# A feed-forward block that starts with two plain column blocks before its seven-product steps

### Which function is being tuned?

```python
def _rmsnorm(x, g):
    xf = x * lax.rsqrt(jnp.mean(x * x, axis=-1, keepdims=True) + EPS)
    return xf * g

def _swiglu(h, wg, wu, wd):
    return (jax.nn.silu(h @ wg) * (h @ wu)) @ wd

for l in range(2):                                   # D_MODEL 1024, D_FF 2816
    x = x + 0.5 * _swiglu(_rmsnorm(x, norm_ffn1[l]), ffn1_gate[l], ffn1_up[l], ffn1_down[l])
    x = x + _mix(_rmsnorm(x, norm_mix[l]), ...)      # convolution, pooling, sparse attention
    x = x + 0.5 * _swiglu(_rmsnorm(x, norm_ffn2[l]), ffn2_gate[l], ffn2_up[l], ffn2_down[l])
return _rmsnorm(x, norm_final)                       # and the caches and states
```

### Which lines change?

One more plain block, and another order of the side work.

Block 1 becomes plain as block 0 is, with its own down projection of block 0 behind it, and the seven-product steps are 9 instead of 10, for blocks 2 to 10. In each start of a feed-forward block ScalarE takes the square root and VectorE the reciprocal before the weight and token sums instead of behind them; the token sums, their splits, the first weight sums and the fourth product's operand (h_sum) are placed between the read-outs of the two plain blocks. In every step the low parts of the activations (act_low) are made behind the additions of chunks 4 and 5 instead of 0 and 1, and the wide weight sum's low part behind chunk 3 instead of chunk 2. The loads follow. The diff, cut: renumbered counters and the changed indices of the step are left out.

```diff
-STEP_N = FB - 1
+STEP_N = FB - 2
 T_STEP = len(ORDER) + KC
-T_FFN = 4 + T_STEP * STEP_N + KC
+T_PLAIN = 8 + KC
+T_FFN = T_PLAIN + T_STEP * STEP_N + KC
...
                 rows(0, 0)
-                for c in range(4):
-                    if c % 2 == 0:
-                        hold(sp, "sp", lo_pool, lp + c + 2)
-                    columns(c, (gate, up)[c // 2], 1, c % 2)
+                for i in (1, 2):
+                    for c in range(4):
+                        if c % 2 == 0:
+                            hold(sp, "sp", lo_pool, lp + 4 * (i - 1) + c + 2)
+                        columns(c, (gate, up)[c // 2], i, c % 2)
+                hold(sp, "sp", lo_pool, lp + 9)
+                rows(0, 1)
+                hold(sp, "sp", lo_pool, lp + 10)
+                rows(1, 0)
...
+                def plain_hi(slot, r, free, loads):
+                    act.wait_ge(tiles, free)
+                    act.wait_ge(loaded[r], ffn_loads(l, f, r) + 16 * loads)
+                    act.activation(w_hi[:, slot, :], raws[r], ACT.Copy).then_inc(hi_done, 1)
+
                 g0 = nf * SUMS_FFN
                 first_hi(l, f, 3, slot3_free)
-                raw_high(0, 1, 0, 0, t0, 2)
-                sum_high(0, 0, gate_sums, g0 + 2, t0)
-                sum_high(0, 2, gate_sums, g0 + 3, t0, 1024)
                 root(norm_no(l, ph), 3)
+                plain_hi(4, 0, t0, 2)
+                plain_hi(5, 1, t0, 2)
+                plain_hi(0, 2, t0 + 1, 2)
+                silu_of(0, 0)
+                silu_of(0, 1)
                 act.wait_ge(h_odd, (norm_no(l, ph) + 1) * (KC // 2))
                 for n in (1, 2, 0):
                     act.wait_ge(t_sums, nf * 9 + (1, 5, 9)[n])
                     act.activation(t_hi[:, n, :, :], t_sum[:, n, :, :], ACT.Copy).then_inc(t_hi_done, 1)
-                silu_of(0, 0)
-                silu_of(0, 1)
-                raw_high(0, 4, 0, 1, t0 + 1, 2)
-                sum_high(0, 6, gate_sums, g0 + 4, t0 + 2, src=raws[1][:, 0:512])
-                raw_high(0, 7, 1, 1, t0 + 2, 2)
+                plain_hi(3, 3, t0 + 4, 2)
                 act_high(0, 0, 0)
                 act_high(0, 0, 1)
-                sum_high(0, 5, up_sums, g0 + 2, t0 + 1)
+                plain_hi(4, 4, t0 + 5, 1)
+                plain_hi(5, 4, t0 + 6, 2)
+                silu_of(1, 0)
+                silu_of(1, 1)
+                raw_high(1, 1, 0, 0, t0 + 3, 3)
+                sum_high(1, 0, gate_sums, g0 + 2, t0 + 3)
+                sum_high(1, 2, gate_sums, g0 + 3, t0 + 3, 1024)
+                act_high(1, 1, 0)
+                act_high(1, 1, 1)
                 act.wait_ge(t4_sums, nf * 5 + 5)
                 act.activation(h_hi[:, 0:4, HT:TOK], h_sum[:, 0:4, HT:TOK], ACT.Copy).then_inc(t4_hi_done, 1)
-                sum_high(0, 8, up_sums, g0 + 3, t0 + 3)
-                sum_high(0, 10, up_sums, g0 + 1, t0 + 4)
+                raw_high(1, 4, 0, 1, t0 + 8, 3)
+                sum_high(1, 6, gate_sums, g0 + 4, t0 + T_PLAIN, src=raws[1][:, 0:512])
+                raw_high(1, 7, 1, 1, t0 + T_PLAIN, 3)
+                sum_high(1, 5, up_sums, g0 + 2, t0 + 8)
+                sum_high(1, 8, up_sums, g0 + 3, t0 + T_PLAIN)
+                sum_high(1, 10, up_sums, g0 + 1, t0 + 7)
...
-                def weight_sums(j, odd, free):
+                def weight_sums(j, odd, free, later=()):
                     a11, a12, a21, a22 = (raws[2 + q // 2][:, 512 * (q % 2):512 * (q % 2) + 512] for q in range(4))
                     s1, s2, s3 = (half(w_sum, odd, n) for n in (10, 5, 8))
                     n0 = u0 + 4 * j
                     pool.wait_ge(tiles, free)
                     for slot in (2, 3):
-                        pool.wait_ge(loaded[slot], ffn_loads(l, f, slot) + 16 * (2 + j))
+                        pool.wait_ge(loaded[slot], ffn_loads(l, f, slot) + 16 * (3 + j))
                     pool.tensor_tensor(s1, a21, a22, ALU.add).then_inc(up_sums, 1)
                     pool.wait_ge(up_sums, n0 + 1)
                     pool.tensor_tensor(s2, s1, a11, ALU.subtract).then_inc(up_sums, 1)
+                    for work in later:
+                        work()
                     pool.tensor_tensor(s3, a11, a21, ALU.subtract).then_inc(up_sums, 1)
                     pool.wait_ge(up_sums, n0 + 3)
                     pool.tensor_tensor(a21, a12, s2, ALU.subtract).then_inc(up_sums, 1)
                     first_lo(c)
                 if nf:
                     low_odd(l, 2 * f)
+                def plain_lo(n, slot, r):
+                    pool.wait_ge(hi_done, h0 + n)
+                    pool.tensor_tensor(w_lo[:, slot, :], raws[r], w_hi[:, slot, :].bitcast(F32), ALU.subtract).then_inc(lo_pool, 1)
+
                 first_lo(3)
-                raw_lo(0, 0, 1, 0, 0)
+                plain_lo(5, 4, 0)
+                plain_lo(6, 5, 1)
                 token_lo(1)
                 token_lo(2)
-                raw_lo(0, 0, 4, 0, 1)
-                raw_lo(0, 0, 6, 1, 0)
-                raw_lo(0, 0, 7, 1, 1)
-                weight_sums(0, 0, t0 + 4)
-                pool.wait_ge(t4_hi_done, nf + 1)
-                pool.tensor_tensor(h_lo[:, 0:4, HT:TOK], h_sum[:, 0:4, HT:TOK], h_hi[:, 0:4, HT:TOK].bitcast(F32), ALU.subtract).then_inc(t4_ready, 1)
+                plain_lo(7, 0, 2)
+                plain_lo(8, 3, 3)
+                plain_lo(9, 4, 4)
+                plain_lo(10, 5, 4)
+                raw_lo(0, 1, 1, 0, 0)
+                def second_half():
+                    pool.wait_ge(t4_hi_done, nf + 1)
+                    pool.tensor_tensor(h_lo[:, 0:4, HT:TOK], h_sum[:, 0:4, HT:TOK], h_hi[:, 0:4, HT:TOK].bitcast(F32), ALU.subtract).then_inc(t4_ready, 1)
+                    raw_lo(0, 1, 4, 0, 1)
+                    raw_lo(0, 1, 6, 1, 0)
+                    raw_lo(0, 1, 7, 1, 1)
+
+                weight_sums(0, 1, t0 + 8, (second_half,))
...
                 tok1, tok2 = slice(0, HT), slice(HT, TOK)
+                recip(norm_no(l, ph))
                 dve.wait_ge(scaled, nf * 6 + 4)
                 dve.tensor_tensor(t_sum[:, 0, :, :], normed[:, :, tok2], normed[:, :, tok1], ALU.subtract).then_inc(t_sums, 1)
                 dve.wait_ge(t_sums, nf * 9 + 1)
                 for n, less in ((1, lambda k: t_sum[:, 0, k, :]), (2, lambda k: normed[:, k, tok2])):
                     for k in range(4):
                         dve.scalar_tensor_tensor(t_sum[:, n, k, :], xT[:, 4 + k, tok2], gain(l, ph, 4 + k), less(k), ALU.mult, ALU.subtract).then_inc(t_sums, 1)
-                weight_sums(0, 0, t0)
-                sum_lo(0, 0, 0, gate_sums)
-                sum_lo(0, 0, 2, gate_sums, 1024)
-
-                recip(norm_no(l, ph))
+
+                def gate_out(i, m):
+                    dve.wait_ge(tiles, t0 + 4 * i + 1 + m)
+                    dve.tensor_tensor(halves(silu[:, m, :]), pair(m), halves(rms[:, :]), ALU.mult).then_inc(gr_done, 1)
+
+                def up_out(i, m):
+                    dve.wait_ge(tiles, t0 + 4 * i + 3 + m)
+                    dve.tensor_tensor(halves(gated[:, m, :]), pair(2 + m), halves(rms[:, :]), ALU.mult).then_inc(up_done, 1)
+                    dve.wait_ge(silu_done, s0 + 2 * i + m + 1)
+                    dve.wait_ge(up_done, nf * 4 + 2 * i + m + 1)
+                    dve.tensor_tensor(gated[:, m, :], gated[:, m, :], silu[:, m, :], ALU.mult).then_inc(gu_done, 1)
+
                 dve.wait_ge(rms_done, norm_no(l, ph) + 1)
+                dve.wait_ge(t_sums, nf * 9 + 9)
                 for m in range(2):
-                    dve.wait_ge(tiles, t0 + 1 + m)
-                    dve.tensor_tensor(halves(silu[:, m, :]), pair(m), halves(rms[:, :]), ALU.mult).then_inc(gr_done, 1)
+                    gate_out(0, m)
                 dve.wait_ge(t_hi_done, nf * 3 + 3)
                 dve.tensor_tensor(t_lo[:, 0, :, :], t_sum[:, 0, :, :], t_hi[:, 0, :, :].bitcast(F32), ALU.subtract).then_inc(t_lo_dve, 1)
                 for m in range(2):
-                    dve.wait_ge(tiles, t0 + 3 + m)
-                    dve.tensor_tensor(halves(gated[:, m, :]), pair(2 + m), halves(rms[:, :]), ALU.mult).then_inc(up_done, 1)
-                    dve.wait_ge(silu_done, s0 + m + 1)
-                    dve.wait_ge(up_done, nf * 2 + m + 1)
-                    dve.tensor_tensor(gated[:, m, :], gated[:, m, :], silu[:, m, :], ALU.mult).then_inc(gu_done, 1)
+                    up_out(0, m)
+                for m in range(2):
+                    act_low(0, 0, m)
+                weight_sums(0, 1, t0 + 3)
+                for m in range(2):
+                    gate_out(1, m)
+                sum_lo(0, 1, 0, gate_sums)
+                sum_lo(0, 1, 2, gate_sums, 1024)
+                for m in range(2):
+                    up_out(1, m)
                 dve.wait_ge(t_lo_pool, nf * 2 + 1)
                 for k in range(4):
                     dve.scalar_tensor_tensor(h_sum[:, k, tok2], xT[:, 4 + k, tok1], gain(l, ph, 4 + k), t_hi[:, 1, k, :].bitcast(F32),
```

(145 more changed lines are left out.)

### What does the profiler show before the change?

How to read it: one execution, slowest core, us unless ns; L and a number is a source line. 1 busy time by engine, 2 the same in 40 slices (tenths; PEclk the granted TensorE clock), 3 DMA queues, 4 the chain that set the end, 5 groups by cost and what they waited for, 6 DMA issues and landing times. The chain is left out here.

```text
span 2350.6 us, 50494 instructions
## 1 busy us (share of the span) xinstructions
PE 2215.3 (94%) x18111; PEld 2095.1 (89%) x18111; DVE 1670.3 (71%) x2714; ACT 1006.8 (43%) x1741; POOL 1330.0 (57%) x919
## 2 busy tenths in 40 slices
PE   6899999999998889999979999999999897999998
PEld 6899999889866889999979999988997587999998
DVE  8777777689363678777787778765965618777775
ACT  5443443532453444443454444445226425444444
POOL 3776675356404477666666677633752046766762
PEclk8999999999999999999999999999999998999999
DMA  4434332223677133323223333221228851333221
GB/s 130 113 93 122 103 106 68 65 64 92 225 269 240 42 94 86 101 89 98 86 61 107 96 107 93 85 75 55 84 87 287 274 165 51 94 92 99 88 78 65
DMA packets 329101, 260.53 MB, mean 111 GB/s; under 512 B 30966, under 2 KB 282608, under 8 KB 328944
## 3 DMA queue, kind: packets, MB, share of 16 engines
q1 hardware_dynamic: 326654, 253.55, 36.0%
q0 software_dynamic: 1920, 4.59, 0.5%
q10 hardware_dynamic: 386, 0.58, 0.1%
HBM read 249.88 MB, written 8.85 MB: 110 GB/s over the span
## 5 line engine op out<-in xcount | busy, mean ns | idle before, releaser
L1082 POOL TENSOR_TENSOR w_lo<-raw,w_hi 128x512 fp32r<-128x512 f32 x480 | 682.4, 1450 | 351.1 <-ACT w_hi L732 349.9
L1795 PE MATMUL ps<-h_hi,w_hi 128*128 128x272 f32 x1280 | 370.2, 289 | 34.6 <-DVE u_tmp L1380 34.6
L1054 POOL TENSOR_TENSOR w_lo<-raw,w_hi 128x1024 fp32r<-128x1024 f32 (+1 forms) x72 | 159.2, 2220 | 385.6 <-ACT w_hi L660 382.3
L1795 PE MATMUL ps<-h_hi,w_lo 128*128 128x272 f32 x1280 | 372.8, 291 | 0.0
L1795 PE MATMUL ps<-h_lo,w_hi 128*128 128x272 f32 x1280 | 370.7, 290 | 0.0
L1734 PE MATMUL ps<-act_hi,w_hi 128*128 128x272 f32 x1408 | 298.3, 293 | 21.8 <-DVE xT L1318 14.6
L737 ACT ACTIVATE w_hi<-w_sum 128x512 fp32r<-128x512 f32 (+1 forms) x200 | 138.3, 717 | 415.3 <-POOL w_sum L1098 227.6
L1734 PE MATMUL ps<-h_hi,w_hi 128*128 128x272 f32 x1312 | 268.8, 295 | 32.5 <-ACT rms L707 14.6
L1734 PE MATMUL ps<-act_lo,w_hi 128*128 128x272 f32 x1408 | 291.2, 288 | 0.0
L732 ACT ACTIVATE w_hi<-raw 128x512 fp32r<-128x512 f32 x400 | 241.9, 625 | 112.7 <-PE ps L1795 76.9
L1734 PE MATMUL ps<-act_hi,w_lo 128*128 128x272 f32 x1408 | 288.9, 286 | 0.0
(11 more groups left out here) (297 smaller groups left out, 4673.5 us busy)
## 6 DMA issues: line engine op xcount, KB each, us to landing
raw<-in_ffn_gate SPq DMA_DIRECT2D x88, 512.0 KB, 4.9
raw<-in_ffn_up SPq DMA_DIRECT2D x88, 512.0 KB, 5.1
raw<-in_ffn_down SPq DMA_DIRECT2D x88, 512.0 KB, 3.7
kp<-in_cache_k SPq DMA_DIRECT2D x128, 256.0 KB, 3.7
vp<-in_cache_v SPq DMA_DIRECT2D x128, 256.0 KB, 4.6
raw<-in_w_in SPq DMA_DIRECT2D x48, 512.0 KB, 3.6
raw<-in_w_o SPq DMA_DIRECT2D x16, 512.0 KB, 6.4
kipages<-in_cache_kidx SPq DMA_DIRECT2D x128, 32.0 KB, 2.1
```

The costliest lines, as they stand in the source:

```text
L1054: pool.tensor_tensor(w_lo[:, c % 6, 0:n], raw[:, c % 3, 0:n], w_hi[:, c % 6, 0:n].bitcast(F32), ALU.subtract).then_inc(units_split, 1)
L1082: pool.tensor_tensor(half(w_lo, odd, n), raws[slot][:, 512 * part_:512 * part_ + 512], half(w_hi, odd, n).bitcast(F32), ALU.subtract).then ...
L1795: ins = pe.matmul(part(bank), half(w, odd, n)[:, P * k:P * (k + 1)], b, start=which in '1567' and k == 0 and n_ == 0, stop=k == 3 and n_ = ...
```

### What were the times without the change?

| | |
|---|---|
| time, median of 3 | 2355.5 us (2349.09 to 2355.86) |
| the profiled execution | 2352.42 us, span 2350.6 us |
| granted TensorE clock, mean | 0.981 |
| PE busy | 2215.3 us (94%), 18111 matmuls |
| DVE (VectorE) busy | 1670.3 us (71%) |
| POOL (GpSimd) busy | 1330.0 us (57%) |
| ACT (ScalarE) busy | 1006.8 us (43%) |

### What did the forecast say?

TensorE was taken to bound the kernel. Starts were to save 43 us over four blocks and later low parts in the steps 12 us, 55 us in all, giving 2300 us, range 2281 to 2326.

### Faster or slower?

New time over old: 0.9779, so faster.

The time after is 2301.67 us (median of 4, 2299.95 to 2303.36) against 2354.81 us before: ratio 0.9779, 95% interval 0.9766 to 0.9791, so 53 us less. The profiled execution has a span of 2300.0 us against 2350.6, which is 50.6 us less, at a mean granted clock of 0.989 against 0.981.

The account below looks back on a forecast made before the run.

Parts of the forecast that it names:

- covering the waits in the starts: Feed-forward block starts: root wait and g2's wait for VectorE go under added plain matmuls; 43 us for four blocks.
- the later low parts in the steps: Steps: additions of chunks 0 to 3 come forward, most of TensorE's 14.6 us of xT waits goes; 12 us.
- TensorE was nearly full in the middle and starved at the starts: Feed-forward blocks: TensorE busy 33.53 of 34 us in the middle, 45.31 of 60 us at the start.
- the sum: Block starts: 19.5 us lost, minus 3, 3, 2 and 1; 10.5 to 11 us saved per block.
- the first read-out: Block starts: reciprocal and token sums stand ahead of it, block 1's first tile needs it; new wait about 3 us.
- the first addition behind h_sum: Block starts: h_sum (5.78 us) stands ahead of the first additions of down; new wait about 2 us.
- The lowered clock: Block starts: granted clock of 0.89 costs 4.8 us of the about 19.5 us lost in each start.
- The other side: Before the first step: side work only pushed along, same wait returns, 4 x 3.0 us matmuls added, 2367 us; slower: 0.02.

### Why the prediction of the total was right, and where its terms were not

The change was expected to save 55 us: 43 us by covering the waits in the starts of the four feed-forward blocks, and 12 us by the later low parts in the steps. It saved 53 us, and both causes are real, but each is worth about half of it. That the total came so close is in part luck: 43 us was too much by about 16 us and 12 us too little by about 13 us, and the two errors cancel.

**The main cause of the result, in two halves.** Moving only the low parts of the activations and of the wide weight sum behind later chunks took the old kernel from 2353.3 to 2328.5 us, 25 us, and undoing only that in the new one cost 27 us. The rest, the second plain block with the root first and the side work spread over it, is worth the other half: 24 us without the later low parts (2353.3 to 2329.0 us) and 27 us with them (2328.5 to 2301.7 us). So the halves add up whichever comes first. Within the second half the root's place is worth 17 us once the plain block is there; how much of it would come from spreading the side work without a second plain block was not tried.

**TensorE was nearly full in the middle and starved at the starts: right.** From the square sum to the step of block 2 (the first that both kernels compute by seven products) it took 65.4, 66.4, 62.7 and 66.4 us before and 55.3, 55.3, 54.4 and 54.5 after, though 24 matmuls were added to each. That is 41.5 us, where the sum said 43; but 5 us of it came with the later low parts alone, made in the old kernel, so the cover itself is worth some 36 us here. The expected new waits were 3 us for the first read-out and 2 us for the first addition behind h_sum. The second was there (1.8 us in each feed-forward block, for xT); the first was not: the last tile of block 0 ran on while the reciprocal and the token sums were made, and no wait for the read-out is booked. In its place stood waits of 1.2 us for the gated product and of 0.5 us for low parts of weights.

**The lowered clock: right in its direction.** The sum laid 4.8 us of each start to it; what the clock alone gave back was not separated from the idle time. In these stretches the granted clock was 0.90, 0.90, 0.92 and 0.90 before, and 0.97, 0.97, 1.00 and 1.00 after, where the longest wait is 1.8 us. These are mixtures of 1.2 and 2.4 GHz. In the second start before, TensorE stood idle for 8.7 us until 830.96 us, and from 826.0 to 835.5 us its granted clock was 0.50; from 836.0 us to the end of that start it was 1.00:

```profile
826.00:835.50 9.50, 4.54 (x20) 4.54 (x21) 7.76 (x11) 5.99 (x11) 7.35 (x5) 0.50 0.01 2
836.00:862.80 26.80, 25.29 (x196) 24.51 (x195) 20.69 (x27) 9.87 (x17) 19.24 (x13) 1.00 0.41 119
```

The Trainium skill, TensorE: Matmul & The Clock Gate, Part 1, says that the gate has only these two levels and that activity is what releases the lower one. The trace agrees: the clock was low behind the idle time and back at 1.00 with the work.

**Missed: the first seven-product step gives back 9.8 us.** The sum ended where this step begins, and held nothing for it. It takes 36.8, 36.2, 35.6 and 36.3 us after, against 33.9, 33.9, 33.9 and 33.4 before. Its high and low parts cannot all be made ahead: halves 6 and 7 and the third up-weight sum go into slots that hold the weights of the down projection just ahead, so they wait for its last chunk. GpSimd in that start (start us, us, line, work):

```profile
1965.29 2.53 POOL L1145 TENSOR_TENSOR h_lo<-h_sum,h_hi 128x1088 fp32r<-128x1088 f32 x1 [4.79 <-ACT h_hi L783]
1967.78 1.77 POOL L1102 TENSOR_TENSOR w_lo<-raw,w_hi 128x512 fp32r<-128x512 f32 x1
1971.77 2.55 POOL L1102 TENSOR_TENSOR w_lo<-raw,w_hi 128x512 fp32r<-128x512 f32 x2 [2.22 <-ACT w_hi L743]
1974.28 1.29 POOL L1121 TENSOR_TENSOR w_sum<-raw,raw 128x512 f32<-128x512 f32 x1
1975.65 1.30 POOL L1123 TENSOR_TENSOR raw<-raw,w_sum 128x512 f32<-128x512 f32 x1
```

The down projection ends at 1971.4 us, and only then do the two low parts and the two sums run; VectorE's first work of the step waits for the last of them until 1977.1, its first combination comes at 1978.2, and g2, the fifth product of the step, has to wait for that. With the two sums put ahead of the two low parts this wait vanished and the step became 1.1 us shorter each time, but the total time could not be told from the kernel after (2299.2 against 2301.7 us). So the order in this queue accounts for some 4.4 of the 9.8 us in the profile.

Where the step's time goes can be read from the distances between the starts of TensorE's matmuls. The four steps are 12.4 us longer after than four settled ones of 33.12 us (before they were 2.6 us longer): 5.6 us at g2's wait, 2.9 us at the wait of the down projection for the low parts of its weights, which GpSimd makes (28.5 us busy in that step against 23.2 before), 2.3 us at a wait for the gated product in two of the four, and 1.5 us in delays of 0.15 us and less. What would take away the waits other than g2's was not tried.

**Mis-sized: the low parts, 12 us forecast, 19.2 us in the settled steps of the trace and 25 to 27 us when moved alone.** The mechanism was right, the price was not. It was taken from TensorE's wait for the addition of a chunk to x, as the profile books it: 14.6 us in 32 waits. One of them in the kernel before, with the records around it (start us, us, PE's work):

```profile
2118.43 0.41 PE L1734 MATMUL ps<-act_hi,w_lo 128*128 128x272 f32 x2
2119.31 0.52 PE L1734 MATMUL ps<-act_hi,w_hi 128*128 128x272 f32 x2 [0.47 <-DVE xT L1318]
2119.66 0.41 PE L1734 MATMUL ps<-act_lo,w_hi 128*128 128x272 f32 x2
```

Pairs of matmuls start every 0.25 us, so the pair at 2119.31 was due at 2118.68: 0.63 us are lost, and 0.10 more on the pair itself, which takes 0.35 us to the next start. The profile books 0.47, because the record of the matmul ahead runs on to its modelled end, past the point where the next could have started. The step falls by 0.80 us, from 33.92 to 33.12; the last 0.07 us are not placed. At 0.80 us each the 32 waits are worth 25.6 us, by this estimate: 25 of them lie in the settled steps, the others in the starts and the block-2 steps. The Trainium skill, Perfetto Trace Analysis, Identifying the Most-Contended Engine, warns that matmul busy time is no good measure of how close a kernel is to its roofline, because pipelined instructions look smaller in the trace than they are. The trace agrees that busy time misjudges what is left: PE was 33.53 us busy of 34 before, which leaves 0.47 and not the 0.80 that were to be had. Here the records look longer, not smaller: they overlap.

**The other side did not come.** The opposite case was that the side work is only pushed along and the wait returns ahead of the first step, 2367 us. Something like it happens without the second plain block: with the root and the reciprocal alone put first in the old kernel, the wait for the root (14.6 us in four) was gone, the first product, g6, waited 30.8 us in four for the token sums' low part, and the time was 2362.9 us, 10 us slower. With two plain blocks the same order is worth 17 us (2318.7 with the root late, 2301.7 with it first), where TensorE has tiles to compute while VectorE does the reciprocal and the sums, and waits for neither.

### What carries over to other kernels?

The order of work on a side engine is worth what it does for the engine that sets the time: the same reordering cost 10 us where TensorE had nothing else to do and brought 17 us where a plain block covered it. Price a wait of a pipelined engine by the distance between the starts of its instructions, not by the idle time that is booked, and multiply by the count of steps: a wait booked with 0.47 us was worth 0.80 us, and the 32 of them some 25 us. And check each term of a sum by a run of its own: a total within 2 us of its forecast hid two terms that were off by 16 and 13 us. When a start is covered, follow the sum one step further: what could not be prepared because a buffer was still in use comes due there.

### What did the runs show of the hardware that I had not expected?

VectorE's subtractions of the same shape varied fourfold with what GpSimd did. Two low parts of the activations in the kernel before, while GpSimd was idle, and two after, while GpSimd ran three subtractions of 128x1024 (start us, us, engine, line):

```profile
1983.70 1.35 DVE L1313 TENSOR_TENSOR act_lo<-gated,act_hi 128x544 fp32r<-128x544 f32 x2
```

```profile
1941.85 5.76 DVE L1346 TENSOR_TENSOR act_lo<-gated,act_hi 128x544 fp32r<-128x544 f32 x2
...
1938.46 8.56 POOL L1131 TENSOR_TENSOR w_lo<-raw,w_hi 128x1024 fp32r<-128x1024 f32 x3
```

That is 0.7 us against 2.9 us for one. It is not so for every instruction on VectorE: two multiplications of the same size that have one input in PSUM (ps) took 0.71 us each in the same stretch, with GpSimd busy throughout, and the ones between them, with both inputs in SBUF, over 2 us:

```profile
1936.02 0.71 DVE L1388 TENSOR_TENSOR gated<-ps,rms 128x544 f32<-128x544 f32 x1
1936.83 2.24 DVE L1391 TENSOR_TENSOR gated<-gated,silu 128x544 f32<-128x544 f32 x1
1939.00 0.71 DVE L1388 TENSOR_TENSOR gated<-ps,rms 128x544 f32<-128x544 f32 x1
1939.82 2.10 DVE L1391 TENSOR_TENSOR gated<-gated,silu 128x544 f32<-128x544 f32 x1
```

The Trainium skill, GPSIMD Engine Reference, section 1 (Specifications), says that GpSimd shares its SBUF interfaces with VectorE, with contention where the VectorE instruction has two SBUF inputs; the slow ones here have two, and the trace agrees: with one input in PSUM there is no slowing to be seen. So work with both inputs in SBUF that is moved on VectorE changes price by what it lands beside.
